# Up projections of a two-layer conv feed-forward in seven block products instead of eight, and the second value tile in front of the logits

**Profile.** The page is one execution under the profiler, slowest core; times in us unless marked ns, Lnnn a source line. Parts: engine busy times, 40 slices in busy tenths (PEclk is TensorE's granted clock), DMA queues, the critical chain, the costliest instruction groups (busy, mean ns, idle before and its releaser), DMA issues.

```text
span 2043.2 us, 23068 instructions
## 1 busy us (share of the span) xinstructions
PE 1953.8 (96%) x9008; PEld 1117.3 (55%) x9008; DVE 652.7 (32%) x1324; ACT 411.7 (20%) x871; POOL 110.3 (5%) x183
## 2 busy tenths in 40 slices
PE   7999999999989899989899999999999999999998
PEld 3767875333333233333333333756888456768863
DVE  1487513222112122211212221543333445433353
ACT  2134213111111011111101112143221023421210
POOL 0000000000000000000000000110000011000000
PEclk9999999999999999999999999999999999999999
DMA  9855368999999999999999999153544434344440
GB/s 344 295 202 191 131 231 333 418 427 428 428 427 428 428 428 427 428 428 427 428 428 428 427 426 369 62 206 114 174 137 164 147 131 165 113 135 154 136 173 33
DMA packets 136421, 582.21 MB, mean 285 GB/s; under 512 B 9848, under 2 KB 56064, under 8 KB 110752
## 3 DMA queue, kind: packets, MB, share of 16 engines
q1 hardware_dynamic: 131808, 574.70, 70.7%
q0 software_dynamic: 4544, 6.57, 1.1%
HBM read 580.18 MB, written 2.63 MB: 285 GB/s over the span
## 4 chain that ended last, share of the span: by engine, by line
PE 75%; DMA 20%; DVE 3%; ACT 1%; issue 1%; SPq 0%; DVEq 0%; ACTq 0%
PE psum L358 51%; DMA ring<-w_gu 11%; PE psum L694 11%; PE psum L636 9%; DMA work<-w_gu 9%; PE psum L2213 1%; DVE work L1854 1%; PE psum L681 1%; PE psum L670 1%; PE psum L1078 1%; DMA ring<-w_ada 0%; PE psum L1120 0%; PE psum L1109 0%; SPq L461 0%; DVE work L1852 0%
## 5 line engine op out<-in xcount | busy, mean ns | idle before, releaser
L358 PE MATMUL psum<-normed,ring 128*128 128x256 f32 (+1 forms) x2400 | 497.1, 368 | 0.0
L358 PEld LDWEIGHTS psum<-normed,ring 128*128 128x128 f32 x2400 | 434.4, 190 | 58.3 <-issue 4.1
L636 PE MATMUL psum<-ring,normed 128*64 128x512 f32 x1024 | 236.3, 615 | 33.0 <-DMA ring<-w_gu 31.8
L636 PE MATMUL psum<-work,normed 128*64 128x512 f32 x1024 | 234.3, 612 | 29.3 <-DMA work<-w_gu 29.3
L358 PE MATMUL psum<-work 128*128 128x128 f32 (+7 forms) x1248 | 227.3, 352 | 1.9 <-ACT work L2554 1.7
L358 PEld LDWEIGHTS psum<-work 128*128 128x128 f32 (+2 forms) x1248 | 151.7, 185 | 87.3 <-issue 74.3
L358 PE MATMUL psum<-ring,work 128*128 128x512 f32 (+1 forms) x464 | 197.5, 578 | 0.1
L636 PEld LDWEIGHTS psum<-ring,normed 128*64 128x64 f32 x1024 | 76.0, 141 | 190.9 <-issue 164.3
L636 PEld LDWEIGHTS psum<-work,normed 128*64 128x64 f32 x1024 | 80.5, 141 | 181.1 <-issue 181.1
L358 PE MATMUL psum<-ring,normed 128*128 128x512 f32 (+1 forms) x368 | 152.3, 567 | 0.7 <-PE psum L358 0.4
L358 PEld LDWEIGHTS psum<-ring,work 128*128 128x128 f32 x464 | 87.4, 190 | 100.0 <-issue 98.7
(11 more groups left out here) (328 smaller groups left out, 1425.0 us busy)
## 6 DMA issues: line engine op xcount, KB each, us to landing
ring<-w_gu SPq DMA_DIRECT2D x64, 2048.0 KB, 27.3
work<-w_gu SPq DMA_DIRECT2D x62, 2048.0 KB, 27.3
work<-w_dn SPq DMA_DIRECT2D x32, 2048.0 KB, 27.2
ring<-w_dn SPq DMA_DIRECT2D x28, 2048.0 KB, 27.5
ring<-w_in SPq DMA_DIRECT2D x23, 2048.0 KB, 10.1
ring<-w_up SPq DMA_DIRECT2D x44, 1024.0 KB, 7.2
ring<-w_down SPq DMA_DIRECT2D x10, 2048.0 KB, 7.8
ring<-w_ada SPq DMA_DIRECT2D x8, 2048.0 KB, 9.0
```

Of the source, the lines that this page charges most:

```text
L358: return pe.matmul(out, lhsT, rhs, start=first, stop=last, **kw)
L636: ins = pe.matmul(b[r], self.hgT[:, 2 * q + k, r], ws[e][:, k, n0:n0 + 512], start=q == 0 and k == 0, stop=q == QUARTERS - 1 and k == 1, s ...
```

**Timings so far.**

| | us |
|---|---|
| median of 3 runs | 2046.13 (2045.11 to 2046.75) |
| the profiled execution | 2044.89 |
| its span, first to last instruction | 2043.2 |
| TensorE busy | 1953.8 |
| DVE, ACT, POOL busy | 652.7, 411.7, 110.3 |
| chunks 2 to 21 of the up projections, layer 0 | 1448 to 1586 |
| the same, layer 1 | about 1829 to 1967 |

**Computes.**

```
x = x + rms_norm(hybrid_mixer(rms_norm(x)))      # attention beside an mLSTM, then w_out
x = x + rms_norm(conv_ffn(rms_norm(x)))

def conv_ffn(hn, w_up, conv_w, conv_b, w_down):
    u = depthwise_conv_centred(hn @ w_up, conv_w, conv_b)   # 3 taps along the tokens
    gate, val = jnp.split(u, 2, axis=-1)
    return (jax.nn.gelu(gate, approximate=True) * val) @ w_down
```

**Patch.** The 128 gate columns and 128 value columns of a chunk are two blocks of outputs, the two tiles of 128 tokens are two blocks of columns, and the even and odd blocks of the width are the two blocks of the sum. Seven products of such blocks with sums of blocks (Winograd's form) stand for eight, for chunks 2 to 21. DVE makes four sums of token blocks once per layer (`x_sums`). POOL makes the sums of weight blocks for each chunk: three go to one of two buffers (`u_sums`), one is written over a weight block in the ring; the chunk sums for `down` are made in the same loop after c = 12 and c = 20. A chunk has two banks, `upb` for value and `up` for gate; DVE adds the products up (`up_totals`), the totals standing in these banks, with one product copied out by ACT first (`first_product`). The activated gate half is written into the bank `up` and read from there. ACT's and DVE's loops run further apart. In attention, mv's second tile moves in front of `logits(l, 0)`. The gain rows' load for the next layer moves into POOL's loop.

```diff
@@ layer_banks
-    u += [("S", l, 0, g) for g in range(4)] + [("mv", l, 1)] + [("S", l, 1, g) for g in range(4)]
+    u += [("mv", l, 1)] + [("S", l, t, g) for t in range(NT) for g in range(4)]
...
-    u += [("up", l, c) for c in range(2, FC)]
+    u += [(name, l, c) for c in range(2, FC) for name in ("upb", "up")]
@@ gpsimd
-            if l + 1 < LAYERS:
-                pool.wait_ge(gain_used, (2 * l + 1) * 2)
-                gain_rows(l + 1, 0)
-            for g in range(SEVENS // 4):
+            def chunk_sums(g):
...
+            for c in range(2, FC):
+                if c == 2:
+                    pool.wait_ge(*B.ready("O", l, 1))
+                elif c >= 4:
+                    pool.wait_ge(*B.ready("up", l, c - 2))
+                if c == 5 and l + 1 < LAYERS:
+                    pool.wait_ge(gain_used, (2 * l + 1) * 2)
+                    gain_rows(l + 1, 0)
+                if c % 2 == 0:
+                    pool.wait_ge(*S.ready("up", l, c // 2))
+                w = slot(S.no(("up", l, c // 2)), KC, 512).rearrange("p (i k) n -> p i k n", k=2)
+                a11, a12, a21, a22 = (w[:, :, k, 256 * part + P * (c % 2):256 * part + P * (c % 2) + P] for part in range(2) for k in range(2))
+                s1, s2, s4 = u_sums[c % 2]
+                step(pool.tensor_tensor(s1, a21, a22, ALU.add))
+                step(pool.tensor_tensor(a21, a11, a21, ALU.subtract))
+                step(pool.tensor_tensor(s2, s1, a11, ALU.subtract))
+                pool.tensor_tensor(s4, a12, s2, ALU.subtract).then_inc(rope_ready, 1)
+                if c in (12, 20):
+                    chunk_sums((c - 12) // 8)
@@ tensor
+        def up_sevens(l, c, w):
...
+            pe.wait_ge(*up_sums_done(l, c))
+            if c == 2:
+                pe.wait_ge(s_ready, l * DOWN_SUMS + 1)
+            empty(*b)
+            empty(*a)
+            for i in range(KC // 2):
+                k, k1 = 2 * i, 2 * i + 1
+                last = i == KC // 2 - 1
+                product(b, 2, w[:, k, val], x3[:, i], i, True)
+                product(b, 1, s1[:, i], x1[:, i], i)
+                ins = product(b, 0, w[:, k1, val], x4[:, i], i)
+                if last:
+                    ins.then_inc(*B.fills(*b))
+                product(a, 1, s2[:, i], x2[:, i], i, True)
+                product(a, 3, s4[:, i], h[:, k1, P:], i)
+                product(a, 0, w[:, k, gate], h[:, k, 0:P], i)
+                ins = product(a, 2, w[:, k1, gate], h[:, k1, 0:P], i)
+            ins.then_inc(*B.fills(*a))
...
-                empty("up", l, c)
-                for part in range(2):
-                    ins = up_part(l, c, part, slice(0, L), range(KC), w)
-                ins.then_inc(*B.fills("up", l, c))
+                up_sevens(l, c, w)
...
             rotated(l, 1)
+            by_token("mv", l, 1, 5)
             logits(l, 0)
-            by_token("mv", l, 1, 5)
             logits(l, 1)
@@ scalar
+            def first_product(c):
+
+                act.wait_ge(*B.ready("up", l, c))
+                act.activation(u_out[c % 2][:, 7], bank("up", l, c)[:, 0:P], ACT.Copy).then_inc(tap_ready, 1)
...
             for c in range(FC):
+                if c >= 2:
+                    first_product(c)
+                    gelu(c - 2)
                 tap(c)
-                if c >= 1:
-                    gelu(c - 1)
+            gelu(FC - 2)
             gelu(FC - 1)
@@ vector
+            step(TT(x1, b12, b11, ALU.subtract))
+            step(TT(x3, b22, b12, ALU.subtract))
+            step(TT(x2, b22, x1, ALU.subtract))
+            TT(x4, b21, x2, ALU.subtract).then_inc(s_ready, 1)
...
+            def up_totals(c):
+
+                filled("upb", l, c)
+                dve.wait_ge(*taps_of(l, c, True))
+                v, a, b = u_out[c % 2], cut(bank("up", l, c), 4), cut(bank("upb", l, c), 4)
+                twice = lambda n: across(v[:, n], 2)
+                step(TT(v[:, 0], a[:, 1], v[:, 7], ALU.add))
+                step(TT(a[:, 2], a[:, 2], v[:, 7], ALU.add))
+                step(TT(v[:, 3:5], b[:, 1:3], twice(0), ALU.add))
+                step(TT(a[:, 3], a[:, 3], v[:, 3], ALU.add))
+                signal(TT(b[:, 0:2], b[:, 0:2], twice(4), ALU.add), *totals_done(l, c))
...
-            for c in range(FC):
-                outer_taps(c)
-                if c >= 1:
-                    hidden(c - 1)
+            for c in range(FC + 2):
+                if 2 <= c < FC:
+                    up_totals(c)
+                if c >= 2:
+                    hidden(c - 2)
+                if 1 <= c <= FC:
+                    outer_taps(c - 1)
                 if c in (FC - 2, FC - 1):
                     weight_sums(c - (FC - 2))
-            hidden(FC - 1)
```

More of the change, by code:

```diff
@@ L281 @@
 SEVENS = 8
+DOWN_SUMS = 1 + SEVENS // 4
 def layer_slots(l):
@@ L2089, in second_block @@
     assert aqk_at + 4 * SEVENS * P <= hid_at and SEVENS % 4 == 0 and SEVENS * 2 == FC - FC % 4 - 4
-    assert hid_at + FC * L <= mqk_at
+    assert hid_at + FC * L + 512 <= mqk_at and aqk_at + 5120 <= hid_at
+    x_sums = Arena(mem.work, xn_at).take(4, KC // 2, P)
+    u_sums = [Arena(mem.work, at).take(4, P) for at in (aqk_at + 4096, aqk_at + 4608, hid_at + FC * L, ex_at + 1536, ex_at + 2048, ex_at + 2560)]
+    u_sums = [u_sums[0:3], u_sums[3:6]]
+    u_out = [hm.rearrange("p t h n -> p (t h) n"), mem.gain.rearrange("p (a b) -> p a b", b=P)]
     R = Arena(mem.route)
@@ L2113, in bank, with up_of, gate_of, totals_done @@
         return psum[:, B.no(name)]
-    kinds = ("mix", "down")
+    def up_of(l, c, part):
+        if c < 2:
+            return bank("up", l, c)[:, part * L:(part + 1) * L]
+        return bank("upb", l, c)[:, 0:L] if part else bank("up", l, c)[:, 2 * P:2 * P + L]
+    def gate_of(l, c):
+        return taps[:, c % 3, 0] if c < 2 else bank("up", l, c)[:, 0:L]
+    def totals_done(l, c):
+        return conv2_ready, l * (2 * FC - 2) + 2 * c - 2
+    def outer_done(l, c):
+        return conv2_ready, l * (2 * FC - 2) + (1 if c == 0 else min(2 * c + 1, 2 * FC - 2))
+    def rope_done(l, n):
+        return rope_ready, l * (2 * NT + FC - 2) + n
+    def up_sums_done(l, c):
+        return rope_done(l, 2 * NT + c - 1)
+    def taps_of(l, c, first=False):
+        return tap_ready, l * (2 * FC - 2) + (c + 1 if c < 2 else 2 * c - (1 if first else 0))
     def sync(sp):
@@ L2396, in up_part, with product @@
             return ins
+        def up_sevens(l, c, w):
+            a, b = ("up", l, c), ("upb", l, c)
+            s1, s2, s4 = u_sums[c % 2]
+            x1, x2, x3, x4 = (x_sums[:, n] for n in range(4))
+            gate, val = slice(P * (c % 2), P * (c % 2) + P), slice(256 + P * (c % 2), 256 + P * (c % 2) + P)
+            def product(name, n, lhsT, rhs, i, fresh=False):
+                return pe.matmul(bank(*name)[:, n * P:(n + 1) * P], lhsT, rhs, start=fresh and i == 0, stop=i == KC // 2 - 1,
+                                 skip_group_check=True)
+            pe.wait_ge(*up_sums_done(l, c))
[16 more added lines that the diff above has]
+            ins.then_inc(*B.fills(*a))
         def up(l):
@@ L2703, in tap @@
             def tap(c):
-                act.wait_ge(*B.ready("up", l, c))
+                if c < 2:
+                    act.wait_ge(*B.ready("up", l, c))
+                else:
+                    act.wait_ge(*totals_done(l, c))
                 if c >= 3:
@@ L2709, in tap @@
                     f = c + FC * part
[L2710 removed]
+                    ins = act.activation(taps[:, c % 3, part], up_of(l, c, part), ACT.Identity,
                                          scale=prm(l, "ffn_w")[:, 3 * f + 1:3 * f + 2], bias=prm(l, "ffn_b")[:, f:f + 1])
                 ins.then_inc(tap_ready, 1)
+            def first_product(c):
+                act.wait_ge(*B.ready("up", l, c))
+                act.activation(u_out[c % 2][:, 7], bank("up", l, c)[:, 0:P], ACT.Copy).then_inc(tap_ready, 1)
             def gelu(c):
[L2715 to L2716 removed]
+                act.wait_ge(*outer_done(l, c))
+                act.activation(gate_of(l, c), taps[:, c % 3, 0], ACT.Gelu_apprx_tanh).then_inc(gelu_ready, 1)
             for c in range(FC):
+                if c >= 2:
+                    first_product(c)
+                    gelu(c - 2)
                 tap(c)
[L2720 to L2721 removed]
+            gelu(FC - 2)
             gelu(FC - 1)
@@ L2941, in vector @@
             normed(l, 1, 1)
+            hp = h.rearrange("p (i k) t -> p i k t", k=2)
+            b11, b12, b21, b22 = (hp[:, :, k, t * P:(t + 1) * P] for k in range(2) for t in range(2))
+            x1, x2, x3, x4 = (x_sums[:, n] for n in range(4))
+            step(TT(x1, b12, b11, ALU.subtract))
+            step(TT(x3, b22, b12, ALU.subtract))
+            step(TT(x2, b22, x1, ALU.subtract))
+            TT(x4, b21, x2, ALU.subtract).then_inc(s_ready, 1)
             def outer_taps(c):
-                dve.wait_ge(tap_ready, l * FC + (c + 1))
+                dve.wait_ge(*taps_of(l, c))
```

(10 more changed lines are left out.)

5 lines of the change are left out of this document (3 added, 2 removed).

**Predicted.** TensorE's own work was taken to bound the kernel. The terms -26.2 + 15.7 + 0.1 + 10.9 - 2.0 + 6.6 sum to +5.1 us, giving 2051 us, 0.25% slower, range 2044 to 2060.

**After the run.** New time over old: 1.0046, so close to no change.

The changed kernel took 2054.39 us (median of 5, 2053.84 to 2056.07) against 2046.06 (median of 5) for the one before: ratio 1.0046, interval 1.0035 to 1.0057. It is slower by 0.46%. The forecast was 2051, slower by 0.25%, range 2044 to 2060. The profiled execution has a span of 2052.3 us against 2043.2, 9.1 us more; the steps are accounted for in it. TensorE's last product ends at 2044.3 against 2035.6, 8.6 us later; the other 0.5 us lies behind it.

What follows compares the result with a forecast made beforehand.

Steps and rivals of the forecast that it cites:

- Step 1: Up products, chunks 2 to 21: 56 records of 128 columns at 0.1116 us, 6.25 us a chunk instead of 6.91; -26.2 us.
- Step 2: POOL's sums hidden in steady state, but chunk sums at c = 12 and 20 stall TensorE 3.94 us: +15.7; gain rows +0.1.
- rival C: Up loop: POOL bounds every chunk, from passes 9% longer; at 1.46 us a chunk takes 6.55 us, total 2063; chance 14%.
- Step 3: DVE and ACT in the up loop: both fit, DVE 4.45 us per 6.25 us chunk, PSUM writes priced as reads; no cost.
- Step 4: Tail into down: its first step waits for banks that DVE's chain frees late, 5.45 us per layer; +10.9 us.
- Step 5: Attention: mv's second tile before the logits removes TensorE's 0.84 us idle, nothing later moves back; -1.0 us per layer, -2.0.
- Step 6: TensorE's clock halves after idle gaps: 1.3 us for each of four gaps, 0.7 per layer's tail; +6.6 us, bounds 0 and 10.2.
- A: Up loop: stalls don't come and the products' gain stays, needing POOL passes of at most about 1.0 us; 2030; chance 6%.
- B: Up loop and tail: the stalls come but the clock holds; 2044.6 us, no change; chance 17%.

Runs made afterwards that it cites:

- halves kernel: Kernel before the change, with every up product of chunks 2 to 21 made as two products of 128 tokens, same arithmetic: 2055.03 us, ratio 1.0051.
- the kernel with one more pass: The kernel of the earlier taps, with one of POOL's four passes of every chunk made twice: 2042.68 us, ratio 0.9990.
- the first experiment: Kernel before the change, with only mv's second tile moved in front of the logits: 2042.83 us, ratio 0.9986.
- The experiment with filled gaps: Changed kernel, with four unused 512-column products before TensorE's wait for the sums of chunks 13 and 21: 2048.29 us, ratio 1.0019.
- the kernel with hidden in front: The kernel of the earlier taps, with gelu(c-2) before first_product(c), hidden(c-2) before up_totals(c), gelu(20) before chunk 21's taps: 2024.69 us, ratio 0.9899.
- the kernel with late weight sums: Changed kernel, with weight_sums(1) behind outer_taps(21) in DVE's queue instead of behind outer_taps(20): 2047.77 us, ratio 1.0013.
- the last kernel: The kernel with hidden in front, with weight_sums(0) as one pass in each of DVE's turns 16 to 19: 2018.87 us, ratio 0.9876.
- the earlier taps: The kernel of both repairs, with weight_sums(0) in DVE's turn 18 and outer_taps(20) before up_totals(21): 2023.88 us, ratio 0.9901.
- chunk sums on DVE: Changed kernel, with down's chunk sums made by DVE instead of POOL: 2034.45 us, ratio 0.9946.
- both repairs: Changed kernel, with chunk sums on DVE, weight_sums(1) behind outer_taps(21), and the gain rows' load in POOL's turn 4: 2026.21 us, ratio 0.9913.

**Why the prediction was right, and where it was off.**

| step | forecast, us | measured in the profiled executions, us |
|---|---|---|
| 1, products | -26.2 | -26.0: 40 x (6.905 - 6.255) |
| 2, POOL's gaps; gain rows | +15.7, +0.1 | +15.0: 4 x (10.00 - 6.25); +0.4 |
| 4, tail into down | +10.9 | about +11.5 |
| 5, mv | -2.0 | -2.8: 2 x (12.98 - 11.60) |
| 6, clock | +6.6 | about +10.6 |
| sum | +5.1 | +8.7 |

The last product of TensorE came 8.6 us later, so the terms account for it; the span grew by 0.5 us more behind that product, in a part that the forecast did not look at.

**Step 1** held to 0.2 us, and the halves kernel shows its one input by itself.

**Step 2** held. sums(12) started at 1503.69, so chunk 10 had ended near 1503.4 and chunk 13 was due at 1515.9; it started at 1519.6, and with its first products further apart the gap cost 3.74 us against 3.94. The difference is that a turn follows the one before after 1.22 us and not 1.35, since its last pass is not waited for. The passes on the ring took 1.27 us, as in the earlier trace rows (154 of 160; the six others 1.34 to 1.60), so rival C had no ground. The gain rows cost 0.4 us and not 0.1.

The margin of step 2, 5.7 against 6.25, stood, but rival C's prices were wrong. By the terms of step 2 it takes passes 12% longer, not 9%, to reach 5.9 us, and at 1.46 us a chunk would take 6.42 with the handovers, not 6.55. By the estimate under the kernel with one more pass it would even be 6.34. None of this entered the sum. The prediction's remark that every DVE pass of the loop has an input in PSUM misses hidden(0) and hidden(1), whose gate half stands in SBUF: in the changed kernel they took 0.65 and 1.51 us instead of 0.42, which held nothing up.

**Step 3** held, PSUM written by DVE included: 0.30 us for 128x128 and 0.43 for 128x256, as for reads. Its turn was 4.5 us. The token sums ended at 1441.9, before chunk 2 at 1446.8.

**Step 4** held in kind and size. The order is that of the forecast to 0.1 us: DVE had freed the banks at T+5.1, T+8.5 and T+10.7 (T = 1582.53, where chunk 21 had ended). The waits by the profile are 0.39, 0.94, 2.28 and 1.01 us, 4.6 in all; by the starts they cost 0.2 to 0.4 us more each, since a product's modelled end lies behind the next one's start and the first products behind a wait are further apart. The first two steps take 19.21 us instead of 12.02; less 1.4 us of low clock that is 5.8 us a layer for 5.45. Moving the weight sums took away the third wait, as the order of the chain says.

**Step 5** was 0.4 us a layer too small, for the reason the first experiment gives. Nothing later moved back.

**Step 6** is where the size was off, by 4.0 us, as much as the whole miss; the other terms' errors cancel to within half a microsecond. I took 1.3 us for each of four gaps. What the clock lost is the stretch at 0.50, halved. Around the chunks' gaps that is nothing and 3.4 us in layer 0, 1.7 and 3.4 in layer 1, of which 1.0 lies inside the gaps. It is 1.7 in each tail, of which 0.3 in all lies inside waits. Together 10.6 us. The low clock at the very end (from 2046.9) costs nothing, since TensorE's last product had ended at 2044.3. The two low stretches around chunk 21's gap lasted 6.8 us, twice the longest I had read from the expert stage of the kernel before, and began 0.9 us before the gap had ended. My bound of 10.2 us, six drops of 1.7, was therefore too low. The experiment with filled gaps bought back 5.5 us, about half of the clock's cost, and 5.8 was to be expected of it (7.5 less the 1.7 us that its tails lost more). For a tail the kernel with hidden in front shows it: the same waits in both layers, a low clock in layer 1 only, and down's first two steps take 15.8 us in layer 0 and 17.3 in layer 1. Why the stretch is twice as long around chunk 21's gap, in both layers (in the kernel with late weight sums only in layer 0), stays open; chunk 13's was not.

The rivals: A fell (passes 1.27 us), B fell (the clock held in one gap of four only), C fell. The reason for the loss is the one that was forecast: TensorE saved 26 us in the products and 2.8 by mv's place; two queues gave back 27 by the order in which work stands in them, and the low clock behind their waits took another 10.6. That the idea itself was sound is shown by the last kernel: with no product changed, only the order on DVE, ACT and POOL and the place of the chunk sums, it is 35 us faster than the changed kernel. Against the saved 26 + 2.8 us it gains 26.

**What to carry to other kernels.**

When work moves onto an engine that feeds the bounding one in every turn, look for what else stands in that engine's queue: with two buffers it cannot work ahead, and a block of one extra turn (5.3 us) comes out at the bound less its slack, 3.7 us here. Count such a gap with its low clock, which by the windows cost half as much again (7.5 us on 15.0). And before a difference of 2 us between two kernels is put down to an edit, look whether it lies in the stretch that the edit touches. A chain of work in front of a stage's first step is worth reordering by the order in which the step needs its banks; what the step needs second belongs behind it.

**What the runs showed of the hardware.**

- A DVE pass of 128x512 with both inputs in SBUF and a POOL pass hold each other, by the order in which they begin. The one that began later was the longer: DVE 0.83 to 1.64 us instead of 0.69, POOL 1.47 to 1.61 instead of 1.27 (the kernels of the earlier taps and of hidden in front). A held DVE pass ended 0.55 us behind the POOL pass in front of it, whatever its own start, so one that begins early in POOL's pass loses most (1.43 us in the last kernel, POOL's at 1.27). The passes of the loop with one input in PSUM were not held, nor did they hold POOL: the first passes of POOL's 40 turns took 1.264 to 1.288 us while DVE was busy 61% of the time. That agrees with the Trainium skill (SBUF — State Buffer, Who interferes with whom), by which a DVE instruction with two SBUF inputs contends with a GpSimd instruction that reads SBUF, and one with at most one SBUF input, outside the two-port modes, does not. The prediction used it for the loop only; for passes moved into the loop it cost the repairs 2.3 us a layer.
- Half clock around a gap of 3.5 us lasted 0, 3.4, 6.8 and 6.8 us in four cases of one execution. After shorter waits, in the tail, their size alone does not tell: with waits of about 1.0 us at most it did not fall at all in two kernels (late weight sums, spread sums). With 1.6 and then 0.9 us it fell at 1579.2 in one (chunk sums on DVE, layer 0) and not in another (both repairs), and with the same waits in both layers it fell in one layer only (hidden in front).
- 128-column float32 records run at 0.1116 us each at full clock in every arrangement tried, alternating banks and weights included (56 of them in 6.25 us, 64 in 7.15).
